# First layer pass: statistics from the transposed tokens, keys and values of six blocks ahead, late weights rounded into the ring

### Which function is being tuned?

```python
h = rms_norm(x, g_mix)                       # x: 4096 tokens x 1024
rq, rk, rv, rg, sq, sk, sv = split(h @ w_in) # 7 column groups of 512
rq, rk = rotary(rq, positions), rotary(rk, positions)
ro = chunkwise_retention(rq, rk, rv)         # state carried over 128-token blocks
ro = rms_norm(ro) * silu(rg)
so = stick_breaking_attention(rms_norm(sq), rms_norm(sk), sv)   # causal sweep
x = x + concat(ro, so) @ w_out
x = x + cross_attention(rms_norm(x), rms_norm(mem))             # w_xq, w_xkv, w_xo
x = x + square(relu(rms_norm(x) @ w_up)) @ w_down
```

### What was edited?

- The row-major tokens are dropped. ScalarE squares a pair of blocks of the transposed tokens (`SQX`, bf16), and 16 matmuls by a column of ones sum them (`ms`); the scales are then found per pair of blocks, not per four.
- `sk` and `sv` of blocks 0 to 5 come first, ahead of block 0's `rk`.
- Positions and frequencies are the first two loads of SyncE, with a semaphore of their own. Only the first half of the tables is made ahead of block 0; the second half is cut into 21 steps, two in each of blocks 2 to 12 (one in the last).
- No chunk is rounded during the mixer. A chunk's first use gets it by a casting DMA straight into the ring; SyncE then writes it from the ring to `wbf` for the three later tiles.

```diff
-    order = [('trig', 0), ('trigs', 0), ('trig', 1), ('trigs', 1)] + [('st', b) for b in range(4)] + [('stn', 0)]
+    order = [('st', 0), ('ms', 0), ('trig', 0), ('trigs', 0), ('stn', 0)]
+    for b in range(EARLY):                      # EARLY = 6
+        order += [('sk', b), ('sv', b)]
+        if b % 2 == 0 and b + 2 < EARLY:
+            order += [('st', b // 2 + 1), ('ms', b // 2 + 1), ('stn', b // 2 + 1)]
+        order.append(('skn', b))
...
+        if 2 <= b < 13:
+            order += [('trig2', step), ('trig2', step + 1)]
+            step += 2
...
+            elif kind == 'ms':                  # TensorE
+                pe.wait_ge(act_done, at['st', b])
...
+                for blk in range(2):
+                    for kc in range(8):
+                        ins = mm(bank(bank_of[kind, b])[:, blk:blk + 1], SQX[:, kc, blk * 128:(blk + 1) * 128], ones[:, 0:1], blk == 0 and kc == 0, kc == 7)
...
-        act.dma_start(out=XR, in_=xrd[0:128, :]).then_inc(xr_in, 16)
-        act.wait_ge(const_in, 16 * 7)
...
-                act.wait_ge(xr_in, 16 * (b + 1))
-                f(XR, XR, AF.Square, 'st', b, accum_out=col(SS + b))
...
+                act.wait_ge(xt_in[b % 3], 16 * (b // 3 + 1))
+                if b:
+                    act.wait_ge(pe_done, at['ms', b - 1])
+                f(SQX, XTB[b % 3], AF.Square, 'st', b)
...
-        def round_chunk(c):                     # GpSimd
-            pool.dma_start(out=wbf[c], in_=wsrcd[c]).then_inc(cast_out[c], 16)
+        def round_chunk(q):
+            if q >= RING:
+                kind, t, n = CHUNKS[q - RING][1]
+                pool.wait_ge(pe_done, at['dn', t, n, 1] if kind == 'dn' else at[kind, t, n])
+                if kind not in ('xk', 'xv'):
+                    pool.wait_ge(kept_out[CHUNKS[q - RING][0]], 16)
+            pool.dma_start(out=WRING[q % RING], in_=wsrcd[CHUNKS[q][0]]).then_inc(first_in[q % RING], 16)
...
         load_tokens(0)
+        load_group(2)
+        load_group(3)
+        load_tokens(1)
         load_group(0)
+        load_tokens(2)
         load_group(1)
-        load_group(2)
-        load_tokens(1)
-        for g in range(3, 7):
+        for g in range(4, 7):
             load_group(g)
-        load_tokens(2)
...
+        pool.wait_ge(pe_done, at['sq', 31])
+        for q in range(RING):
+            round_chunk(q)
...
-            if u % 3 == 0 and cast < N_CHUNKS:
-                round_chunk(CAST_ORDER[cast])
-                cast += 1
+            for q in LOADS[u]:
+                if q < N_CHUNKS:
+                    round_chunk(q)
...
+            for q in KEEPS[s]:                  # SyncE
+                sp.wait_ge(*chunk_in(q))
+                sp.dma_start(out=wbf[CHUNKS[q][0]], in_=WRING[q % RING]).then_inc(kept_out[CHUNKS[q][0]], 16)
```

More of the change, by code:

```diff
@@ L27 @@
 N_CHUNKS = 52
-CAST_ORDER = list(range(28)) + list(range(36, 44)) + list(range(28, 36)) + list(range(44, 52))
 RING = 4
@@ L32 @@
 GROUP_COLS = [512, 1024, 2560, 3072, 0, 1536, 2048]
+EARLY = 6
 def own(b):
@@ L52, in mixer_order @@
 def mixer_order():
-    order = [('trig', 0), ('trigs', 0), ('trig', 1), ('trigs', 1)] + [('st', b) for b in range(4)] + [('stn', 0)]
+    order = [('st', 0), ('ms', 0), ('trig', 0), ('trigs', 0), ('stn', 0)]
[4 more added lines that the diff above has]
+        order.append(('skn', b))
+    step = 0
     for b in range(NB):
         c = b - 1 - b % 2
+        ahead = b // 2 + 1
+        late = EARLY <= 2 * ahead < NB and not own(b)
+        if late:
+            order.append(('st', ahead))
         order += [('rk', b), ('rv', b)]
[L58 to L65, removed]
+        if c > 0:
+            order += [('sc', c)] if own(b) else [('rgm', c), ('sqn', c)]
+        if b >= EARLY:
+            order += [('sk', b), ('sv', b)]
+        if late:
+            order.append(('ms', ahead))
+        if 2 <= b < 13:
+            order += [('trig2', step), ('trig2', step + 1)]
+            step += 2
         if own(b) and c > 0:
             order.append(('u', c))
-        order.append(('skn', b))
+        if b >= EARLY:
+            order.append(('skn', b))
         if b:
             order.append(('kv', b - 1))
+        if late:
+            order.append(('stn', ahead))
         if own(b):
@@ L76, in mixer_order @@
                 order.append(('post', c - 2))
-        if b % 4 == 3 and b + 1 < NB:
-            order.append(('stn', (b + 1) // 4))
+        if b == 13:
+            order.append(('trigs', 1))
     order += [('rgm', 31), ('sqn', 31), ('sc', 31), ('u', 31), ('un', 31), ('post', 29), ('post', 31)]
@@ L174, with keep_plan @@
 LOADS = load_plan()
+def keep_plan():
+    begun = {}
+    for s, pieces in enumerate(PLAN):
+        for p in pieces:
+            if p[0] in ('op', 'xq', 'x2', 'up', 'dn') and p[1] == 0:
+                begun.setdefault(chunk_for(*p[:3]), s)
+    keeps = [[] for _ in PLAN]
+    for q, s in begun.items():
+        keeps[s].append(q)
+    return keeps
+KEEPS = keep_plan()
+assert all(s < N_UNITS for s, qs in enumerate(LOADS) for q in qs if q < N_CHUNKS)
 def build_program(at):
@@ L183, in din @@
         return nc.dram_tensor(name, list(shape), dt, kind="ExternalInput").ap()
-    xrd = din("xr", [SEQ, D], F32)
     xtd = din("xt", [D, SEQ], F32)
@@ L258, in build_program @@
     XTB = [cut.bf(2048).rearrange("p (k t) -> p k t", k=8) for _ in range(3)]
-    XR = cut.f32(1024)
+    SQX = cut.bf(2048).rearrange("p (k t) -> p k t", k=8)
     COS = [roT[:, 3].rearrange("p g t -> p (g t)").bitcast(F32).rearrange("p (b d) -> p b d", b=16), cut.f32(1024).rearrange("p (b d) -> p b d", b=16)]
@@ L272, in build_program @@
     SQF = [SQ2[:, 0:512], SQ2[:, 512:1024]]
+    LATE = [VV[:, 4 * i:4 * i + 4, :].rearrange("p a n -> p (a n)").bitcast(F32) for i in range(2)]
+    ANGLES = [[a.rearrange("p (b d) -> p b d", b=16) for a in pair] for pair in ((RT4, SQ2), LATE)]
     G = cut.f32(512)
@@ L305, in build_program @@
     pe_done, act_done, dve_done, pool_done = sem("pe_done"), sem("act_done"), sem("dve_done"), sem("pool_done")
-    const_in, xr_in, mem_in = sem("const_in"), sem("xr_in"), sem("mem_in")
+    const_in, pos_in, mem_in = sem("const_in"), sem("pos_in"), sem("mem_in")
     win_in = [sem("win%d_in" % i) for i in range(7)]
@@ L309, in build_program, with chunk_in @@
     rkT_in, rqT_in, skT_in, sqT_in, roT_in = (sem(n + "_in") for n in ("rkT", "rqT", "skT", "sqT", "roT"))
-    cast_out = [sem("cast%d_out" % i) for i in range(N_CHUNKS)]
+    kept_out = [sem("kept%d_out" % i) for i in range(N_CHUNKS)]
     ring_in = [sem("ring%d_in" % i) for i in range(RING)]
+    first_in = [sem("first%d_in" % i) for i in range(RING)]
+    def chunk_in(q):
+        return (first_in[q % RING], 16 * (q // RING + 1)) if q < N_CHUNKS else (ring_in[q % RING], 16 * ((q - N_CHUNKS) // RING + 1))
     wk_in = [sem("wk%d_in" % i) for i in range(3)]
@@ L317, in build_program @@
     order = mixer_order()
-    jobs = [it for it in order if it[0] in GROUPS]
+    jobs = [it for it in order if it[0] in GROUPS or it[0] == 'ms']
     bank_of = {it: i % 5 for i, it in enumerate(jobs)}
@@ L372, in released @@
                     pe.wait_ge(reads[r[0]], at[r[1:]])
-        pe.wait_ge(const_in, 16 * 7)
+        pe.wait_ge(pool_done, at['init'])
         for kind, b in order:
@@ L387, in tensor_program @@
                 t_.up(ins, kind, b)
+            elif kind == 'ms':
+                pe.wait_ge(act_done, at['st', b])
+                last = before[kind, b]
+                if last:
+                    pe.wait_ge(act_done if last[0] == 'sv' else dve_done, at[('free',) + last])
+                for blk in range(2):
+                    for kc in range(8):
+                        ins = mm(bank(bank_of[kind, b])[:, blk:blk + 1], SQX[:, kc, blk * 128:(blk + 1) * 128], ones[:, 0:1], blk == 0 and kc == 0, kc == 7)
+                t_.up(ins, 'ms', b)
             elif kind == 'sc':
@@ L451, in weights @@
             q = chunk_for(kind, t, n)
-            pe.wait_ge(ring_in[q % RING], 16 * (q // RING + 1))
+            pe.wait_ge(*chunk_in(q))
             return WRING[q % RING]
@@ L602, in scalar_program @@
             if kind == 'st':
-                act.wait_ge(xr_in, 16 * (b + 1))
-                f(XR, XR, AF.Square, 'st', b, accum_out=col(SS + b))
-                if b + 1 < NB:
-                    own_wait()
-                    act.dma_start(out=XR, in_=xrd[(b + 1) * 128:(b + 2) * 128, :]).then_inc(xr_in, 16)
+                act.wait_ge(xt_in[b % 3], 16 * (b // 3 + 1))
+                if b:
+                    act.wait_ge(pe_done, at['ms', b - 1])
+                f(SQX, XTB[b % 3], AF.Square, 'st', b)
             elif kind == 'stn':
+                act.wait_ge(dve_done, at['em', b])
                 own_wait()
-                f(col(LNV, 4), col(SS + 4 * b, 4), AF.Ln, bias=EPS, scale=1.0 / 1024)
+                f(col(LNV, 2), col(M1 + 2 * b, 2), AF.Ln)
                 own_wait()
```

(92 more changed lines are left out.)

### Where does the old version spend its time?

One profiled execution on the slowest core, in us unless ns is written; L12 is line 12 of the kernel. 1 busy time (PEld: TensorE's weight loads), 2 busy tenths in 40 slices (PEclk: granted clock), 3 DMA queues, 4 the chain that ended last, 5 costly groups with the idle time before them and its releaser, 6 DMA issues.

```text
span 2028.6 us, 30166 instructions; the slowest of 8 cores (1997.7 to 2028.6 us)
## 1 busy us (share of the span) xinstructions
PE 1374.3 (68%) x8044; PEld 604.6 (30%) x8044; DVE 1289.8 (64%) x2435; ACT 1061.8 (52%) x1881; POOL 402.6 (20%) x388
## 2 busy tenths in 40 slices
PE   0058787878835473567787745777777278895898
PEld 0013333333313131222333322333333123342343
DVE  4446665766665676666989857788998678332122
ACT  0213333333256467667685676776857769324432
POOL 1000001010012332223343222333322224000000
PEclk9969988999857585788999867998999599997899
DMA  9408877777358986588769744566896257563244
GB/s 159 87 21 109 112 102 94 136 128 132 63 136 140 169 162 117 104 151 154 153 148 212 153 79 86 133 143 141 168 209 149 60 115 150 156 199 108 88 146 146
DMA packets 430997, 264.57 MB, mean 130 GB/s; under 512 B 363440, under 2 KB 397232, under 8 KB 429104
## 3 DMA queue, kind: packets, MB, share of 16 engines
q1 hardware_dynamic: 406912, 202.86, 46.8%
q0 software_dynamic: 19312, 43.00, 14.3%
q10 hardware_dynamic: 4608, 16.78, 3.5%
HBM read 209.08 MB, written 35.65 MB: 121 GB/s over the span
## 4 chain that ended last, share of the span: by engine, by line
PE 29%; DVE 26%; DMA 16%; ACT 14%; issue 12%; SPq 2%; DVEq 1%; ACTq 0%; POOL 0%; POOLq 0%
PE ps L367 29%; DMA s_BIGB<-s_BIGB 11%; ACT s_BIGB L587 11%; DVE s_BIGB L789 10%; DVE s_BIGB L974 6%; ACT L587 2%; DVE s_BIGA L789 2%; DVE s_BIGB L798 2%; DVE s_BIGA L793 2%; DVE s_st L804 1%; DMA s_BIGB<-xr 1%; DMA s_BIGB<-pos 1%; SPq L1182 1%; DMA out<-s_BIGA 1%; DMA s_BIGA<-s_BIGB 1%
## 5 line engine op out<-in xcount | busy, mean ns | idle before, releaser
L587 ACT ACTIVATE s_BIGB<-ps 128x512 f32<-128x512 f32 (+4 forms) x1105 | 681.8, 689 | 328.0 <-PE ps L367 201.6
L367 PE MATMUL ps<-s_BIGA 128*128 128x512 bf16 (+1 forms) x2688 | 645.6, 393 | 45.2 <-DVE s_BIGA L793 23.1
L974 DVE TENSOR_TENSOR_SCAN s_BIGB<-s_BIGB 128x257 bf16<-128x257 f32 (+1 forms) x576 | 408.4, 752 | 249.6 <-ACT s_BIGB L587 232.6
L367 PE MATMUL ps<-s_BIGA,s_BIGB 128*128 128x512 bf16 x1472 | 376.7, 415 | 205.0 <-DVE s_BIGA L793 119.3
L1111 POOL TENSOR_TENSOR s_BIGB<-s_BIGB 128x512 bf16<-128x512 bf16 (+1 forms) x288 | 347.2, 1206 | 796.1 <-ACT s_BIGB L587 795.9
L789 DVE TENSOR_TENSOR s_BIGB<-s_BIGB 128x512 bf16<-128x512 bf16 (+3 forms) x678 | 384.4, 606 | 5.6
L367 PEld LDWEIGHTS ps<-s_BIGA 128*128 128x128 bf16 x2688 | 255.7, 101 | 346.6 <-issue 88.6
L367 PEld LDWEIGHTS ps<-s_BIGA,s_BIGB 128*128 128x128 bf16 x1472 | 148.7, 104 | 402.4 <-issue 268.7
L367 PE MATMUL ps<-s_BIGB,s_VV 128*64 128x128 bf16 x2176 | 129.6, 244 | 157.7 <-DMA s_BIGB<-s_BIGB 115.4
L367 PE MATMUL ps<-s_KT,s_sqT 64*128 64x512 bf16 (+1 forms) x576 | 122.4, 416 | 141.8 <-ACT s_BIGB L587 132.6
L789 DVE TENSOR_TENSOR s_BIGB<-ps,s_BIGB 128x256 f32<-128x256 f32 (+2 forms) x176 | 89.2, 541 | 178.5 <-PE ps L367 172.0
(11 more groups left out here) (72 smaller groups left out, 769.7 us busy)
## 6 DMA issues: line engine op xcount, KB each, us to landing
s_BIGA<-wbf SPq DMA_DIRECT2D x184, 512.0 KB, 4.0
wbf<-wsrc POOLq DMA_DIRECT2D x52, 512.0 KB, 7.4
s_BIGB<-xr ACTq DMA_DIRECT2D x32, 512.0 KB, 4.3
s_BIGB<-xt POOLq DMA_DIRECT2D x16, 512.0 KB, 9.7
s_BIGA<-xt SPq DMA_DIRECT2D x32, 256.0 KB, 5.1
out<-s_BIGA SPq DMA_DIRECT2D x32, 256.0 KB, 3.6
s_BIGA<-win POOLq DMA_DIRECT2D x7, 1024.0 KB, 38.1
s_BIGB<-s_BIGB SPq DMA_TRANSPOSE x320, 3.5
```

Source lines behind the costliest of these rows:

```text
L367: return pe.matmul(out, lhsT, rhs, start=start, stop=stop, skip_group_check=True)
L587: t_.up(act.activation(out=out, in_=in_, func=func, **kw), *name)
L974: t_.up(dve.tensor_tensor_scan(out=RUN[u % 2][:, hh, 0:n + 1], data0=o[:, 0, hh, 0:n + 1], data1=o[:, 1, hh, 0:n + 1], initial=first, op0= ...
```

### What were the times without the change?

| what | value |
|---|---|
| timed | 2056.57 us median of 3 (2014.24 to 2065.73) |
| profiled execution | 2030.12 us, span 2028.6 us (slowest core; all cores 1997.7 to 2028.6) |
| busy | PE 68%, DVE 64%, ACT 52%, POOL 20% |
| 0 to 92 us | PE 0, DVE 40.06, ACT 12.50 us busy |
| 200 to 500 us, per 100 us | PE 78.50, 81.89, 81.73 us busy; DMA share 0.78, 0.75, 0.74 |
| 600 to 800 us, per 100 us | PE 46.64, 60.81; DVE 57.69, 73.54 us busy; DMA share 0.91, 0.82 |
| 1200 to 1400 us | DVE 159.28 us busy; DMA share 0.55 |
| PE waits for transposing DMAs, 90 to 540 us | 19.5 us in 7 waits, longest 8.4 |
| PE waits for DVE's scaled weights, 90 to 540 us | 119.3 us in 7 waits, 92.5 of them the first |
| first loads of `win` (7 of 1 MB) | median 38.1 us from issue to landing |

### What did the forecast say?

The gain was to lie in the first 92 us, where TensorE waits for serial work on other engines. From the profiled 2030 us, 55 less in the mixer and 10 lost in the sweep gave about 1985, with luck 1975; range 1935 to 2025.

### Did it help?

The kernel now needs 0.52% more time.

| | before | after |
|---|---|---|
| median of 20 runs | 2018.19 us | 2030.43 us |
| lowest | 2006.1 us | 2017.24 us |
| profiled execution | 2030.12 us, span 2028.6 | 2030.38 us, span 2028.5 |
| HBM read, written | 209.08, 35.65 MB | 165.04, 31.46 MB |

The ratio of after to before is 1.0052, with a 95% interval of 1.0027 to 1.0078. The kernel is half a per cent slower. Undisturbed runs enter this ratio; the medians hold all runs.

What follows compares the result with a forecast made beforehand.

Steps and rivals of the forecast that it cites:

- The step that failed in the sweep: Sweep: taking over 24 rounding DMAs adds 85 us of DMA time, ring reads become as many writes; 10 us lost.
- the rounding DMAs: DMAs moved from mixer to sweep: each was priced at 3.5 us of all DMA engines.
- The rival that the prediction named: Sweep: GpSimd and SyncE wait in order, 2 us per first-tile chunk, 88 us, giving 2063 us; chance of slower 0.07.
- 62 us forecast: Mixer start: with positions issued first, TensorE starts near 30 us, 62 us earlier.
- DVE ends the first table near 26 us: Mixer start: positions issued at 1 us land in 3.9 us, so DVE finishes the first table near 26 us.
- 55 us forecast at its end: Whole mixer: 62 + 13 + 12 - 12 - 8 - 12 = 55 us less.
- 13 us for a late row load: Mixer: the later wait for a row load disappears, a gain of 13 us.
- 12 us for late transposes: Mixer: of TensorE's 19.5 us of waits for transposes perhaps 12 us go.
- early keys 12: Mixer: early keys' transposes share DMA engines with the window of weight loads, costing about 12 us.
- second table 8: Mixer: the second table's 21 us return on DVE, which has idle time, so 8 us count as cost.
- summing matmuls 12: Mixer: 16 groups of summing matmuls on a TensorE that is 80% busy cost 12 us.
- some luck: Last step of the total: some luck in the mixer's rate makes 1975 us likeliest, from about 1985.

### Why was the prediction wrong?

**Main cause.** The kernel became half a per cent slower, 2030.43 us against 2018.19. The gain of the mixer was real, and it was spent between units 64 and 128 of the sweep. There, on the profiled cores, 31 casting transfers run where 6 ran before, each beside a write back of the same chunk, while the sweep waits for its transposes. The median core took 281.2 us for these units, against 240.6. With ring loads that read chunks already in bf16, at the same places, with the same waits and the same write back, it took 244.5 us. With the waits for the write back taken away it took 279.9 us, and without any write back 258.6 us. So most of the loss comes with the transfers themselves and not with the order of the queues: casting loads alone cost 18 us, casting loads with write backs 39, write backs with plain loads at most 4. With the weights handled as before (rounded in HBM, 24 chunks in the mixer and 28 in the sweep, and read from there into the ring) and all else of the change kept, the kernel took 1991.56 us, a ratio of 0.9866 to the 2018.73 us of the kernel before.

**How it works.** A casting load that writes 512 KB took 3.8 us of all 16 DMA engines, a plain one 1.9 us. In these units two slots use up one chunk and the ring holds four, so the loads follow each other closely. The transposes shared the engines with them and landed in 6.9 us instead of 4.2; TensorE's waits for them rose from 35.0 to 75.2 us, ScalarE's from 19.6 to 66.8 us on the profiled cores. TensorE's clock fell with these waits, from 0.93 to 0.86 granted, and its 1149 matmuls of these units took 20 us longer, so that part of the loss passes through the clock. The Trainium skill, "DMA: Bandwidth & Descriptors", section "Queues, rings and completion order", says that each DMA engine takes turns between its queues packet by packet. The trace fits this: transposes and casting loads sit in different queues (q1 and q0), and the transposes are slowed and not shut out.

**The step that failed in the sweep.** The prediction priced the rounding DMAs well (3.5 us each, measured 3.8). It then added the 24 extra ones as one lump of 85 us of DMA time to a stretch 0.8 to 0.9 busy, took the write backs for no more than the ring reads they replace, and counted 10 us lost, without asking in which units the transfers land. By stage it looks otherwise. From unit 64 to 128 there are 25 more, 25 by 3.8 or 95 us of DMA time, in 240 us that were already 0.81 busy: 194 + 95 = 289 us of packet time in 240 us (an estimate; the trace has 313 us in the 295.6 us that the stretch then took). In units 0 to 64 there are 17 or 18 in place of 22, the transposes land in 3.1 us and not 4.5 (medians over the cores), and the median core gained 14.7 us there. Net, the sweep lost 28 us to unit 287 (-14.7 + 40.6 + 1.9), where 10 had been counted. Without these 18 us the kernel would have taken some 2012 us (an estimate), inside the range of 1935 to 2025; the 33 us that the mixer fell short by, below, would have done as much.

**The rival that the prediction named.** It had GpSimd and SyncE stall in order, 2 us for each of 44 chunks, 88 us in all. GpSimd does stand still for 68.5 us between units 64 and 128, but taking the waits away (SyncE then writes other data to HBM and waits for no chunk) gave 1.3 us to the median core of the profiled run and 9.6 us to the kernel, 2020.82 us in place of 2030.43. The intervals of the two ratios to the kernel before overlap (0.9998 to 1.0042 without the waits, 1.0027 to 1.0078 with them). So this rival was true in part at most, at about a ninth of its price.

**The start: 62 us forecast, 47.8 measured.** TensorE's first projection was to come at 30 us and came at 44.7, against 92.5 before. The positions landed even sooner than assumed, in 1.9 us. But the step "DVE ends the first table near 26 us" missed that DVE's list has the first pair's statistics ahead of the table, and those need tokens that land at 16.1 us, a table load and a square by ScalarE and sums by TensorE. The table started at 20.7 us.

**The rest of the mixer: 55 us forecast at its end, 21.6 measured.** Two terms, 13 us for a late row load and 12 us for late transposes, were read from one core, which was the slowest. Its sweep began at 576.5 us, the median core's at 552.2; between the two profiled cores the change is 44.3 us (576.5 to 532.2). On core 0 of the kernel before the row loads never held ScalarE for longer than 4.3 us, and TensorE's waits for transposes came to 9.2 us and not 19.5. On the median core the lead over the kernel before was 46.3 us at the first projection, 27.6 us at the query transpose of block 5, 34.6 us at that of block 31, and 21.6 us at the first unit. From the first projection to block 31 it fell by 11.7 us. There the prediction had two gains of 25 us and three costs of 32 us (early keys 12, second table 8, summing matmuls 12), a fall of 7. That the sum is near is luck in part, as the gains were hardly there; what took 18.7 us before block 5 stays open, as no run takes these costs apart. The last 13 us went to a cost that I had not counted: GpSimd issues four casting ring loads as soon as the last projection is done, just ahead of the last transposes, and that of the rotated queries then took 15.6 us and not 2.4 (medians over the cores). With the weights as before it took 2.4 us, and the first unit came 10 us sooner.

**The base.** The sum started at the profiled 2030.12 us. Over 20 runs the kernel before had a median of 2018.19 us, so the kernel before was 12 us faster than the sum took it to be: a time of 1985 us is a gain of 33 us from there and not of 45. The last step, from 1985 to 1975 us for "some luck", had no row behind it.

**Left open.** The DMA share alone doesn't order the runs: with plain loads and the write back the transfers took 217 us of DMA time (0.89 of 244.1), with casting loads and no write back 221 us (0.85 of 259.5), yet the second was 14 us slower on the median core. So a casting load seems to delay transposes by more than its busy time. Two things about it differ, and no run takes them apart: it reads 1 MB of f32 where a plain load reads 512 KB, and it converts. One trait that could matter is the length of its packets: 39.9% of 295.6 us on 16 engines by 4464 packets is 0.42 us each, 23.4% of 244.1 us by 4329 is 0.21 us each (estimates). The clock is open too: it stood at 0.86 in these units with casting loads, with and without the write back, and at 0.92 with plain ones, so part of the 14 us may be its. A lower rate of casting loads in these units was not tried.

### What carries over to other kernels?

Price moved transfers by the stage in which they land and at the rate at which that stage consumes them, not over the whole of the phase. A transfer that costs little where the engines that need DMA have slack (24 roundings in the mixer cost 3 us) can cost much of its DMA time where each unit waits for a transpose (95 us more of it, with the write backs beside it, cost 40.6 us in units 64 to 128). Removing a round trip through HBM is no gain if it pins the dear half, the casting, to the busiest stretch; bytes fell by 44 MB read here, and the time rose. Before using waits of the profiled core as terms of a sum, look whether the other cores have them too; and where the time is that of the slowest core, look at more than the median one (the median core lost 1.3 us by the waits, the kernel perhaps 9.6).

### What did the hardware show that was not expected?

The packets of a casting load of a 128x2048 chunk held the DMA engines for twice as long as those of a plain one: 3.8 us against 1.9, and 7.6 us against 4.8 from issue to landing. Without write backs beside it a casting load took 3.5 us (41.0% of 259.5 us by 30) and landed in 6.3.

Four roundings behind each pair's token load in the mixer, 52 in all, delayed the sweep by 58 us (588.8 against 530.6 us at the first unit), while one or two per pair, 24 in all, left the last query transpose only 3 us later than none (503.4 against 500.5). In the run with plain ring loads, the DMA issues of 200 to 590 us read:

```profile
wbf<-wsrc POOLq DMA_DIRECT2D x48, 512.0 KB, 12.5
...
s_BIGB<-s_BIGB SPq DMA_TRANSPOSE x25, 9.0
```

The transposes of the mixer's rotated keys and queries took 9.0 us in the median there, against 4.5 us with the weights as before (20 roundings in this window) and 2.4 us with the whole change, which rounds nothing in the mixer. The DMA issues of 200 to 500 us, with the weights as before and then with the whole change:

```profile
wbf<-wsrc POOLq DMA_DIRECT2D x20, 512.0 KB, 10.0
...
s_BIGB<-s_BIGB SPq DMA_TRANSPOSE x24, 4.5
```

```profile
s_BIGB<-s_BIGB SPq DMA_TRANSPOSE x23, 2.4
```

From 24 to 52 casting transfers the delay grew much faster than their number. Whether the number or the bursts of four did it, no run tells.
